# Routed expert rows by indirect DMA through DRAM instead of by selection matmuls

### What is the reference?

```python
def moe_swiglu(h, w_router, b_router, w_g, w_u, w_d):   # h (256, 1024), 8 experts of width 3584
    logits = jnp.einsum('nd,de->ne', h, w_router) + b_router
    top_logit, top_idx = lax.top_k(logits, TOP_K)
    gates = jax.nn.softmax(top_logit, axis=-1)
    ...
    def run_block(args):                                # 128 rows of one expert
        tok, e = args
        xb = h[tok]
        return (jax.nn.silu(xb @ w_g[e]) * (xb @ w_u[e])) @ w_d[e]
    out = lax.map(run_block, (tok_buf.reshape(n_blocks, MOE_BLOCK), block_e))
    out = out.reshape(total, d) * gate_buf[:, None]
    return jnp.zeros_like(h).at[tok_buf].add(out)
...
        tokens = modulate(rmsnorm(x, g_ffn[l]), sh2, sc2).reshape(-1, d)
        x = x + gt2 * y[:n_lat].reshape(b, s, d)
    return rmsnorm(x, g_final)
```

### What does the change do?

Token rows are stored to DRAM (`h_store`, normalised rows; `y_store`, rows of `x`). For each visit TensorE multiplies `pick` with a small table `vals` (gate, token number, one) and VectorE makes a row index and a gate for each of the 128 places of the block; unused places point to spare rows past the 256. GpSimd gathers the rows with an indirect DMA into `xe_rows`, TensorE turns them with eight transposes, and ScalarE and VectorE split them into `xe_hi` and `xe_lo`. The result of a visit is scaled by gate and `gate_row` in one VectorE instruction and added to rows of `y_store` by an indirect DMA with `compute_op=add`. At the end the rows are read back, the last RMSNorm is made on rows, and the output leaves as (256, 1024). The input arrays `vals`, `spare` and `g_row` are new.

```diff
-        t_hi = at("t_hi", e1, [P, 2, D], f32r)
-        t_lo = at("t_lo", e1 + 8 * KB, [P, 2, D], f32r)
+        h_rows = at("h_rows", e1, [P, 2, D])
+        x_rows = at("x_rows", e1 + 8 * KB, [P, 2, D])
+        xe_rows = at("xe_rows", e1, [P, D])
+        gate_row = at("gate_row", e1 + 4 * KB, [P, D])
+        fin = at("fin", e1 + 8 * KB, [P, 2, D])
+        fin_sq = at("fin_sq", e1, [P, D])
...
+        g_row = ff_normed[:, 0:D // SEQ, SEQ:TOK]
+        h_store = nc.dram_tensor("h_store", (SEQ + P, D), f32, kind="Internal").ap()
+        y_store = nc.dram_tensor("y_store", (SEQ + P, D), f32, kind="Internal").ap()
...
-            for k in range(KT):
-                sp.wait_ge(out_ready, k + 1)
-                sp.dma_start(out_t[k * P:(k + 1) * P, :], x[:, k, 0:SEQ]).then_inc(out_done, 16)
-            sp.wait_ge(out_done, 16 * KT)
+            sp.wait_ge(last_given, 16)
+            for t in range(2):
+                sp.dma_start(fin[:, t, :], y_store[t * P:(t + 1) * P, :]).then_inc(fin_loaded[t], 16)
+            for t in range(2):
+                sp.wait_ge(out_ready, t + 1)
+                sp.dma_start(out_t[t * P:(t + 1) * P, :], fin[:, t, :]).then_inc(out_done, 16)
+            sp.wait_ge(out_done, 16 * 2)
...
+            pool.nop().then_inc(rows_free, 1)
+            pool.wait_ge(moe_fills, 2)
+            for store in (h_store, y_store):
+                for half in range(2):
+                    pool.dma_start(store[SEQ:SEQ + P, half * EC:(half + 1) * EC], zeros[:]).then_inc(zeros_stored, 16)
+            for t in range(2):
+                pool.wait_ge(tok_copied, 2 * t + 2)
+                pool.dma_start(h_store[t * P:(t + 1) * P, :], h_rows[:, t, :]).then_inc(h_stored, 16)
+            for t in range(2):
+                pool.wait_ge(tok_copied, 2 * t + 6)
+                pool.dma_start(y_store[t * P:(t + 1) * P, :], x_rows[:, t, :]).then_inc(x_stored, 16)
+            pool.wait_ge(zeros_stored, 4 * 16)
+            pool.wait_ge(h_stored, 2 * 16)
+
+            def take(v):
+
+                pool.wait_ge(row_ready, v + 1)
+                if v:
+                    pool.wait_ge(sent, v)
+                nc.gpsimd.indirect_dma_start(xe_rows[:], None, h_store, bass.IndirectOffsetOnAxis(ap=take_row[:, 0:1], axis=0)).then_inc(rows_taken, 16)
+
+            def give(copied, value, done):
+
+                pool.wait_ge(copied, value)
+                nc.gpsimd.indirect_dma_start(y_store, bass.IndirectOffsetOnAxis(ap=give_row[:, 0:1], axis=0), y_rows[:], None,
+                                             compute_op=ALU.add).then_inc(done, 16)
+
+            def expert(q):
+
+                give(y_copied, q + 2, given)
+                pool.wait_ge(given, 16 * (q + 1))
+                pool.nop().then_inc(rows_free, 1)
+                take(q + 1)
+
+            take(0)
+            pool.wait_ge(x_stored, 2 * 16)
+            for q in range(NE):
+                expert(q)
+            pool.wait_ge(route_ready, 1)
+            for f in range(FULL):
+                used = pool.value_load(full_i[0:1, 1, f:f + 1], min_val=0, max_val=1)
+                with pool.If(used > 0):
+                    expert(f + NE)
+                with pool.Else():
+                    pool.nop()
+            give(last_copied, 1, last_given)
...
-                nc.scalar.activation((t_hi if g < 4 else t_lo)[:, g // 2 % 2, g % 2 * 512:(g % 2 + 1) * 512], ps[:, 6 + g % 2, :],
+                nc.scalar.activation((h_rows if g < 4 else x_rows)[:, g // 2 % 2, g % 2 * 512:(g % 2 + 1) * 512], ps[:, 6 + g % 2, :],
                                      ACT.Copy).then_inc(tok_copied, 1)
...
+            act.wait_ge(h_stored, 2 * 16)
+            for half in range(2):
+                act.wait_ge(gate_spread, half + 1)
+                nc.scalar.activation(gate_row[:, half * 512:(half + 1) * 512], ps[:, 1 + half, :], ACT.Copy).then_inc(gate_copied, 1)
...
-            def copy_rows(v):
-
-                act.wait_ge(mm_done, v * MOE_N + DENSE_CHUNKS)
-                act.wait_ge(y_zeroed, 1)
-                act.wait_ge(back_done, v * 4 + 1)
-                for a in range(2):
-                    nc.scalar.activation(y_rows[:, a * 512:(a + 1) * 512], ps[:, 6 + a, :], ACT.Copy).then_inc(y_copied, 1)
...
-                act.wait_ge(put_turned, q + 1 + 1)
-                nc.scalar.activation(put[:], ps[:, 1, 0:2 * P].rearrange("p (t c) -> p t c", t=2), ACT.Copy).then_inc(put_copied, 1)
...
-            copy_rows(act.value_load(full_n[0:1, 0:1], min_val=0, max_val=FULL) + NE)
-
-
-            act.wait_ge(x_final, 1)
-            squares(ff_normed, x, SEQ, sq_done)
-            root(2 * DEPTH, SEQ)
+            load_sqrt()
+            for t in range(2):
+                act.wait_ge(fin_loaded[t], 16)
+                own.link(nc.scalar.activation(fin_sq[:], fin[:, t, :], ACT.Square, accum_out=ssq[:, t:t + 1]))
+                nc.scalar.activation(col[:, t:t + 1], ssq[:, t:t + 1], ACT.Sqrt, scale=1.0 / D, bias=eps_t[:, 0:1]).then_inc(fin_std, 1)
...
+            def find_rows(v):
+
+                dve.wait_ge(indexed, v + 1)
+                V.tensor_copy(found[:], ps[:, 5, 0:3]).then_inc(found_copied, 1)
+                dve.wait_ge(found_copied, v + 1)
+                V.scalar_tensor_tensor(out=row_f[:], in0=found[:, 2:3], scalar=spare[:, 0:1], in1=found[:, 1:2], op0=ALU.mult,
+                                       op1=ALU.add).then_inc(row_found, 1)
+                dve.wait_ge(row_found, v + 1)
+                V.tensor_copy(gate_of[:, ds(v + 1, 1)], found[:, 0:1])
+                V.tensor_tensor(row_of[:, ds(v + 1, 1)], row_f[:], spare[:, 1:2], ALU.add)
+                V.tensor_tensor(take_row[:], row_f[:], spare[:, 1:2], ALU.add).then_inc(row_ready, 1)
+
+            find_rows(0)
+            for half in range(2):
+                if half:
+                    dve.wait_ge(gate_spread, 1)
+                k = ((DEPTH - 1) * NMOD + 5) * KT + 4 * half
+                V.tensor_tensor(diag[:], ident[:].unsqueeze(1).to_broadcast([P, 4, P]), mods[:, k:k + 4, 0:1].to_broadcast([P, 4, P]),
+                                ALU.mult).then_inc(gdiag_done, 1)
...
             def copy_sent(v):
-                dve.wait_ge(sent, v + 1)
-                for a, bank in ((0, 5), (1, 0)):
-                    V.tensor_copy(xe_lo[:, 4 * a:4 * a + 4, :], ps[:, bank, :].rearrange("p (b c) -> p b c", b=4)).then_inc(xe_lo_done, 1)
...
-            def add_back(v):
-
-                dve.wait_ge(back_added, v * 4 + 1)
-                for a in range(4):
-                    dve.wait_ge(back_done, v * 4 + (a + 1) + 1)
-                    for b in range(2):
-                        k = 2 * a + b
-                        ins = V.scalar_tensor_tensor(out=x[:, k, 0:SEQ], in0=ps[:, BACK_BANKS[a], b * SEQ:(b + 1) * SEQ],
-                                                     scalar=mods[:, ((DEPTH - 1) * NMOD + 5) * KT + k, 0:1], in1=x[:, k, 0:SEQ], op0=ALU.mult, op1=ALU.add)
-                    ins.then_inc(back_added, 1)
+            def copy_rows(v, copied):
+
+                dve.wait_ge(mm_done, v * MOE_N + DENSE_CHUNKS)
+                dve.wait_ge(rows_free, v + 1)
+                V.tensor_copy(give_row[:], row_of[:, ds(v, 1)])
+                V.scalar_tensor_tensor(out=y_rows[:], in0=ps[:, 6:8, :].rearrange("p b c -> p (b c)"), scalar=gate_of[:, ds(v, 1)], in1=gate_row[:],
+                                       op0=ALU.mult, op1=ALU.mult).then_inc(copied, 1)
+
+            dve.wait_ge(y_zeroed, 1)
+            dve.wait_ge(gate_copied, 2)
...
-                dve.wait_ge(put_turned, q + 1)
-                for t in range(2):
-                    ins = V.tensor_scalar(pick_g[:, t, :], iota[:], slot[:, t, ds(q, 1)], gate_at[:, t, ds(q, 1)],
-                                          ALU.is_equal, ALU.mult)
-                ins.then_inc(pick_g_ready, 1)
                 build_pick(q + 1)
+                copy_rows(q, y_copied)
...
-                add_back(q)
+                find_rows(q + 1)
...
-            add_back(dve.value_load(full_n[0:1, 0:1], min_val=0, max_val=FULL) + NE)
-            V.memset(full_e[:], 0.0).then_inc(x_final, 1)
-
-            add_squares(ff_normed, SEQ, 0, KT, 2 * DEPTH)
-            make_diag(std_done, 2 * DEPTH + 1, SEQ).then_inc(diag_done, 1)
-            dve.wait_ge(spread_done, 2 * DEPTH + 1)
-            for k in range(KT):
-                V.scalar_tensor_tensor(out=x[:, k, 0:SEQ], in0=x[:, k, 0:SEQ], scalar=g_final[:, k:k + 1], in1=ps[:, 5, 0:SEQ],
-                                       op0=ALU.mult, op1=ALU.mult).then_inc(out_ready, 1)
+            copy_rows(dve.value_load(full_n[0:1, 0:1], min_val=0, max_val=FULL) + NE, last_copied)
+            dve.wait_ge(g_loaded, 16)
+            for t in range(2):
+                dve.wait_ge(fin_std, t + 1)
+                own.link(V.reciprocal(col[:, t:t + 1], col[:, t:t + 1]))
```

(130 more changed lines are left out.)

### Where does the old version spend its time?

The page is one execution under the profiler, slowest core; times in us unless marked ns, Lnnn a source line. Parts: engine busy times, 40 slices in busy tenths (PEclk is TensorE's granted clock), DMA queues, the critical chain, the costliest instruction groups (busy, mean ns, idle before and its releaser), DMA issues.

```text
span 2548.1 us, 34651 instructions
## 1 busy us (share of the span) xinstructions
PE 2393.0 (94%) x12800; PEld 1967.1 (77%) x12801; DVE 1814.8 (71%) x1939; ACT 1404.3 (55%) x1344; POOL 0.7 (0%) x8
## 2 busy tenths in 40 slices
PE   6998899998999998979896999999999999999997
PEld 4886577786877886966786888888888888888886
DVE  3676989544323344779764989898989898989896
ACT  4244733524334325354455676777777777777774
POOL 0000000000000000000000000000000000000000
PEclk9998999998999999989896999999999999999999
DMA  7432023432443233522444999999999999999994
GB/s 257 135 130 83 1 83 116 133 114 84 132 148 125 86 92 126 199 83 67 159 155 162 339 357 339 354 344 347 348 343 353 339 363 332 365 333 364 334 361 165
DMA packets 337159, 557.52 MB, mean 219 GB/s; under 512 B 9921, under 2 KB 175553, under 8 KB 336833
## 3 DMA queue, kind: packets, MB, share of 16 engines
q1 hardware_dynamic: 337088, 556.57, 62.0%
HBM read 555.49 MB, written 1.05 MB: 218 GB/s over the span
## 4 chain that ended last, share of the span: by engine, by line
PE 48%; DVE 8%; ACT 3%; issue 2%; DMA 0%; DVEq 0%; ACTq 0%; SPq 0%
PE ps L1506 32%; PE ps L1882 12%; DVE w_lo L1416 2%; DVE conv L1115 1%; PE ps L1843 1%; DVE x L1440 1%; DVE w_lo L922 1%; PE ps L1762 1%; PE ps L1867 1%; ACT w_hi L850 1%; DVE nbias L1181 1%; ACT w_hi L531 0%; PE ps L1597 0%; ACT normed L600 0%; ACT h_hi L603 0%
## 5 line engine op out<-in xcount | busy, mean ns | idle before, releaser
L1416 DVE TENSOR_TENSOR w_lo<-moe_raw,w_hi 128x2048 fp32r<-128x2048 f32 x252 | 575.3, 2289 | 65.0 <-ACT w_hi L850 58.6
L850 ACT ACTIVATE w_hi<-moe_raw 128x2048 fp32r<-128x2048 f32 x216 | 413.8, 1919 | 140.9 <-PE ps L1506 96.7
L1506 PE MATMUL ps<-w_hi,xe_hi 128*128 128x512 f32 x1008 | 399.5, 396 | 11.7 <-DVE w_lo L1416 6.7
L1506 PE MATMUL ps<-w_lo,xe_hi 128*128 128x512 f32 x1008 | 393.7, 391 | 0.0
L1506 PE MATMUL ps<-w_hi,xe_lo 128*128 128x512 f32 x1008 | 393.5, 390 | 0.0
L922 DVE TENSOR_TENSOR w_lo<-raw,w_hi 128x2048 fp32r<-128x2048 f32 x101 | 231.2, 2290 | 200.4 <-ACT w_hi L531 200.0
L1506 PE MATMUL ps<-h_hi,w_hi 128*128 128x512 f32 (+1 forms) x864 | 326.6, 378 | 41.1 <-DVE w_lo L922 31.6
L1416 DVE TENSOR_TENSOR w_lo<-raw,w_hi 128x2048 fp32r<-128x2048 f32 x126 | 288.6, 2291 | 55.0 <-ACT w_hi L850 27.0
L1506 PE MATMUL ps<-h_lo,w_hi 128*128 128x512 f32 (+1 forms) x864 | 318.1, 368 | 0.0
L1506 PE MATMUL ps<-h_hi,w_lo 128*128 128x512 f32 (+1 forms) x864 | 317.4, 367 | 0.0
L1115 DVE SCALAR_TENSOR_TENSOR conv<-zpad,dw,conv 128x512 f32<-128x512 f32 (+1 forms) x480 | 260.4, 611 | 0.1
(11 more groups left out here) (279 smaller groups left out, 3469.6 us busy)
## 6 DMA issues: line engine op xcount, KB each, us to landing
moe_raw<-in_w_moe_down SPq DMA_DIRECT2D x126, 1024.0 KB, 7.0
moe_raw<-in_w_moe_gate SPq DMA_DIRECT2D x108, 1024.0 KB, 6.9
raw<-in_w_moe_up SPq DMA_DIRECT2D x108, 1024.0 KB, 6.9
raw<-in_w_in SPq DMA_DIRECT2D x44, 1024.0 KB, 5.3
ada_raw<-in_w_ada SPq DMA_DIRECT2D x40, 1024.0 KB, 6.7
raw<-in_w_moe_gate SPq DMA_DIRECT2D x18, 1024.0 KB, 6.9
moe_raw<-in_w_moe_up SPq DMA_DIRECT2D x18, 1024.0 KB, 7.4
raw<-in_w_ff_gate SPq DMA_DIRECT2D x11, 1024.0 KB, 5.3
```

The lines of the kernel that those rows point to most:

```text
L850: nc.scalar.activation(moe_parts(slot_)[0], moe_slot(slot_), ACT.Copy).then_inc(hi_done, 1)
L1416: V.tensor_tensor(lo, moe_slot(slot_), hi.bitcast(f32), ALU.subtract).then_inc(lo_done, 1)
L1506: ins = mm(out, lhs, rhs, start=first and a == 0, stop=last and a == len(parts) - 1)
```

### How fast was the old version?

| what | value |
|---|---|
| median of 3 runs | 2548.03 us (2544.27 to 2550.74) |
| the profiled execution | 2550.01 us, its span 2548.1 us |
| PE (TensorE matmul) busy | 2393.0 us, 94% of the span |
| DVE (VectorE) busy | 1814.8 us, 71% |
| ACT (ScalarE) busy | 1404.3 us, 55% |
| POOL (GpSimd) busy | 0.7 us |
| DMA | 557.52 MB, mean 219 GB/s |

### What was predicted before the run?

The prediction took the matrix engine to bound the kernel over the nine expert visits; 2548 - 55 (matmuls removed) + 9 (late weights) + 2 (first gather) = 2504 us, range 2488 to 2538 us.

### Did it help?

The kernel now needs 0.65% less time.

The changed kernel takes 2530.03 us (median of 4 runs, 2528.63 to 2532.35) against 2546.15 us before on the same chip: a ratio of 0.9935, 95% interval 0.9918 to 0.9953. The gain is small but clear of the noise: 16 us, 0.65%, where the forecast took off 44 (2548 to 2504).

The account below looks back on a forecast made before the run.

Parts of the forecast that it names:

- TensorE bounds the visits, so each microsecond of matmuls removed is one won: Nine expert visits: the matrix engine bounds them; 7.2 us removed less 1.1 added wins 6.1 us a visit, 55 in nine.
- 9 us for weights that come late: Expert visits: 9 us of waits allowed for late weights, as faster visits plus gathers and scatter-adds near the fullest stretch's 384 GB/s.
- hidden, as forecast: Each visit: gather, scatter and their waits run beside some 100 us of other work and should be hidden.
- the fear that adding into DRAM rows would cost 9 us in each visit: Visits: adding into DRAM rows occupies full DMA engines, say 9 us each; weights then bound, about 2575 us; slower given 0.09.
- The start of the visits, 2 us more: First gather: needs an index, a store and a round trip where the pick took 32 matmuls; 2 us more.
- The tail, about as long: From last result copy to end: scatter-add, reload, norm on rows and store replace the old tail at about the same length.

### Why the gain was real but less than half of the forecast

The cause: at two places of each visit TensorE's queue was not what set the time. The removed matmuls filled holes in which TensorE would have waited for VectorE anyway, and when they left, the waits appeared. For the larger one this is shown: six filler matmuls put back at the place of the first part of the give-back, 2.6 us of work in each visit, left the visit at 123.53 us (123.51 without). The same six a little later, where TensorE does not wait, made it 126.1 us. The smaller one, at the end of a visit, is read from the trace and was not tested by a run.

**TensorE bounds the visits, so each microsecond of matmuls removed is one won (7.2 us removed, 1.1 added, 6.1 won a visit): this step failed.** A busy share of 99% was taken as proof that nothing else bounds, but matmuls that fill a hole count as busy too. A visit went from 126.36 to 123.51 us, 2.85 us less. Read from the timelines of a visit:

| place in a visit | before | after | difference | by the forecast |
|---|---|---|---|---|
| last transposes of the hidden block to the last down set | 4.18 us | 2.59 us | -1.6 | -2.8 |
| first set to second set (12 give-back matmuls before) | 3.32 us | 3.30 us | 0.0 | -2.4 |
| four give-back matmuls ahead of the first down set | 0.9 us | none | -0.9 | -0.9 |
| transposes to the third set | 1.36 us | 0.36 us | -1.0 | 0 |
| waits early in the visit, for `xe_lo` and `w_lo` | none | 0.6 us | +0.6 | 0 |

The sum, -2.9 us, agrees with the periods. In the first line 32 pick matmuls and two transposes left (3.74 us) and eight transposes came (0.9 us); TensorE then waited 1.12 us for the chain of transposes, `hu_hi` on ScalarE and `hu_lo` on VectorE. In the second line the time is a VectorE chain, `e_hid` 0.69 us and then `w_lo` 2.28 us. Moving that `w_lo` ahead of `e_hid` took the kernel from 2530 us to 2506.6 us (visits 121.72 us), while the same move without the change gave only 0.4 us a visit. The fourth line was not forecast: VectorE no longer adds results back to `x` (3.22 us, just ahead of that `w_lo`), and TensorE's wait of 0.75 us for it is gone. The last fits VectorE's new order: scaling `y_rows` (1.27 us) now stands ahead of a `w_lo`, and `xe_lo` is made just ahead of the first set. Both are read from the order of instructions; no run tested them.

**The clock was no term of the sum.** In three of eight visits the new wait was followed by seven or eight weight matmuls at a pitch of 0.43 us instead of 0.23, 1.6 us each time:
```profile
2024.00:2028.00 4.00, 1.85 (x12) 1.41 (x12) 3.36 (x3) 1.92 (x2) 0.00 (x0) 1.00 1.03 291
2028.00:2031.20 3.20, 3.20 (x10) 2.46 (x9) 3.20 (x3) 0.48 (x1) 0.00 (x0) 0.52 0.93 266
2031.20:2036.00 4.80, 4.80 (x22) 3.95 (x21) 3.15 (x2) 2.90 (x2) 0.00 (x0) 0.96 1.05 399
```
The seventh number behind the window is the granted clock: 0.52, near the lower of the two levels (1.2 of 2.4 GHz), after a stretch in which PE was busy for 1.85 of 4.00 us. With the hole filled, or closed by the moved instruction, no visit of the profiled runs had such a stretch; why three visits had it and five with the same hole had not, no run shows. The Trainium skill, page Perfetto Trace Analysis, section Matmul Optimizations, says that the matmul engine scales its power with utilization and that matmuls should run back to back. As far as it goes the trace agrees: in the eight measured visits the granted clock fell, to 0.52, only behind the unfilled hole, and in three of them.

**9 us for weights that come late: wrong, it was zero.** The argument ran from the DMA share, 0.94 before, and from the 384 GB/s of the fullest stretch. From 1500 to 2400 us the share rose from 0.95 to 1.00 and the rate from 349 to 363 GB/s, yet TensorE, ScalarE and VectorE waited for no transfer there, and with all gathers and scatter-adds inside the visits left out, the kernel took 2528.7 us instead of 2530. The transfers, which took 9.0 us (gather) and 13.1 us (scatter-add) from issue to landing, are hidden, as forecast. The same run answers the fear that adding into DRAM rows would cost 9 us in each visit (2575 us): it cost none that the noise lets see. The Trainium skill, page Perfetto Trace Analysis, section Identifying the Most-Contended Engine, calls the occupancy of 16 DMA engines misleading; this case bears that out, with 1.00 beside no wait of a compute engine for a transfer.

**The start of the visits, 2 us more: it was 5.4.** From the router's matmuls to the first weight matmul it took 31.96 us before (1356.04 to 1388.00) and 37.38 us after (1354.50 to 1391.88); with filler matmuls in the visits it was 37.3 to 37.8. The gather was not the reason: its rows were being turned at 1382.8. By the chain of waits VectorE's last routing steps start 5.3 us later (26.4 us behind the router's first matmul, 21.1 before), behind the row search and two steps of the gate row:
```profile
1377.29 0.68 DVE L1473 TENSOR_TENSOR diag<-ident,mods 128x512 f32<-128x512 f32 x1
1380.14 0.69 DVE L1473 TENSOR_TENSOR diag<-ident,mods 128x512 f32<-128x512 f32 x1 [2.17 <-PE ps L1928]
...
1388.14 2.29 DVE L1500 TENSOR_TENSOR w_lo<-raw,w_hi 128x2048 fp32r<-128x2048 f32 x1
1390.35 1.28 DVE L1505 TENSOR_TENSOR xe_lo<-ps,xe_hi 128x512 fp32r<-128x512 f32 x2
```

**The tail, about as long: right.** From the last result copy to the end it was 19.8 us before (2528.34 to 2548.1) and 19.0 us after (2510.1 to 2529.1). In place of the adding back, squares and norm across features stand a scatter-add and a reload:
```profile
2511.66 5.99 DMA y_store<-y_rows,give_row
2517.65 0.02 issue
2517.67 3.82 DMA fin<-y_store
```

All of the 19.0 us between the two spans: ahead of the router -1.5 (variation between runs), its stretch +5.4, the visits -22.1, the tail -0.8. The forecast had 0, +2, -55 and +9, and 0. Three slow stretches of 1.6 us are in the visits' share. The range, 2488 to 2538 us, held the time, but only as it was wide: the gain was 16 us where 44 were forecast.

### What carries over to other kernels?

Before counting removed work as time won, look at what stands behind it in the same queue: when would the next instruction's inputs have been ready without it? A busy share of 99% says only that the engine had something to do. Work that goes from a hole gains nothing until the chain that makes the hole is shortened too, here by one VectorE instruction moved into time in which that engine waited, which brought another 23 us where the change itself had brought 16. The Trainium skill, page Perfetto Trace Analysis, section Optimization Strategy, advises to find the gaps on the engine and the semaphore and instruction that end each; the runs here show one kind that is easily missed, a gap that other work fills.

### Not expected of the hardware

- A float32 matmul statement is two instructions in the trace, at 0.22 us each for 256 columns; six statements gave 12, twelve gave 24 and 5.27 us.
- The DMA engines ran at a share of 1.00 and 363 GB/s over 900 us, and TensorE, ScalarE and VectorE waited for no transfer.
- A stretch of 3.3 us with only eight small instructions in it was followed by half clock in three of eight visits, with or without the indirect transfers, and in two of eight with filler elsewhere in the visit; never when it was filled or 1.5 us long.
